# Where four low-order weight parts are subtracted: VectorE's convolutions or GpSimd

### Which function is being tuned?

```python
h = rmsnorm(x, g_mix_pre[l]) * (1.0 + sc_m) + sh_m
p = h @ w_in                       # 1024 x 2816: hyena 3x256 | q, k, v 3x512 | LRU 2x256
...
def hyena_mixer(p, conv_w, conv_b, filt, hy_bias):
    u = conv_centred(p, conv_w, conv_b)
    v, x1, x2 = jnp.split(u, 3, axis=-1)
    k_f = hyena_filters(L, *filt)
    z = v
    for n, gate in enumerate((x1, x2)):
        z = gate * (fft_conv(z, k_f[:, n]) + hy_bias[n] * z)
    return z
...
y = jnp.concatenate([y_hy, y_na, y_lru], axis=-1) @ w_out
```

### Which lines change?

Four subtractions, of keys 0, own gate 1 (the second convolution's gate at the core's own tokens), queries 1 and keys 3, leave GpSimd's list and are made by VectorE inside `convolve`: one behind the later stages of each convolution and one in the middle of the products with the filter (row 4 of 8, behind a wait until VectorE's earlier operations have ended). They count on a semaphore of their own (`llod`), and the readers of `w_lo` and the SyncE queue pick the right one by `split_weights`. Two counters of the spectrum that always rose together (`kv_rd`, `kv_ok`) become one.

```diff
--- before.py
+++ after.py
@@ -116,6 +116,7 @@
 LAST = [max(j for j, job in enumerate(JOBS) if job[0] == fi) for fi in range(len(FEATS))]
 MOD_JOB = [j for j, job in enumerate(JOBS) if job[0] == MOD]
 SEQ_JOBS = FIRST[len(SEQ_FEATS)]
+DVE_RESTS = tuple(FEATS.index(feat) for feat in (("k", 0), ("h2", 1), ("q", 1), ("k", 3)))
 WIN_TURN_BEFORE = {3: 0, 4: 1}
 GATES_AFTER = {7: 0, 8: 1, 10: 2, 11: 3}
 ACT_ONLY = SEQ_JOBS
@@ -414,11 +415,12 @@
         late_out = nc.dram_tensor("late_out", (4, D), F32, kind="Internal").ap()
         spec = nc.dram_tensor("spec", (2, RAD, P, 2, HY), F32, kind="Internal").ap()
         lraw_ld = [sem("lraw_ld0"), sem("lraw_ld1")]
+        llod = sem("llod")
         lfree = [sem("lfree0"), sem("lfree1")]
         lhi, llo, ljob, x_r, k_bias, e_lod = [sem(n) for n in ("lhi", "llo", "ljob", "x_r", "k_bias", "e_lod")]
         kraw_ld = [sem("kraw_ld0"), sem("kraw_ld1")]
-        khi, klo, kjob, kv_rd, kv_ok, k_acc, e_hi, e_lo, x_lod = [
-            sem(n) for n in ("khi", "klo", "kjob", "kv_rd", "kv_ok", "k_acc", "e_hi", "e_lo", "x_lod")]
+        khi, klo, kjob, kv_rd, k_acc, e_hi, e_lo, x_lod = [
+            sem(n) for n in ("khi", "klo", "kjob", "kv_rd", "k_acc", "e_hi", "e_lo", "x_lod")]
         f1_ps, f1_cp, f1_ev, p_ok, v_ok, i2_ps = [sem(n) for n in ("f1_ps", "f1_cp", "f1_ev", "p_ok", "v_ok", "i2_ps")]
         row_ok, half_ps = sem("row_ok"), sem("half_ps")
         w3_ok, h_hi, h_lo, h_ld, k_norm = [sem(n) for n in ("w3_ok", "h_hi", "h_lo", "h_ld", "k_norm")]
@@ -538,6 +540,14 @@
 
             return ps[:, 2 * e:2 * e + 2, :].rearrange("p a b -> p (a b)")[:, HALF - WIN:HALF + CTX]
 
+        def split_weights(engine, fi):
+
+            made = sum(f <= fi for f in DVE_RESTS)
+            if fi in DVE_RESTS:
+                engine.wait_ge(llod, made)
+            else:
+                engine.wait_ge(llo, fi + 1 - made)
+
         def evacuated(engine, j):
 
             engine.wait_ge(lfree[j % 2], j // 2 + 1)
@@ -572,7 +582,7 @@
             def lat_raw(fi):
 
                 if fi >= 2:
-                    sp.wait_ge(llo, fi - 1)
+                    split_weights(sp, fi - 2)
                 f = TILE_OF[FEATS[fi][0]] + FEATS[fi][1]
                 sp.dma_start(raw[:, fi % 2, :].rearrange("p (k n) -> p k n", n=P), w_in[:, :, f * P:(f + 1) * P]).then_inc(lraw_ld[fi % 2], 16)
 
@@ -603,7 +613,7 @@
             def spectrum_store(n):
 
                 m, ri = n // 2, PART[n]
-                sp.wait_ge(kv_ok, n + 1)
+                sp.wait_ge(kv_rd, n + 1)
                 for side, j in enumerate((PLUS[m], MINUS[m])):
                     for o in range(2):
                         sp.dma_start(spec[o, j, :, ri, :], kev[:, n % 2, side, o * HY:(o + 1) * HY]).then_inc(ks_out[n % 2], 16)
@@ -1210,7 +1220,8 @@
             for fi in range(3, len(FEATS)):
                 if fi == len(FEATS) - 2:
                     late_columns()
-                lat_rest(fi)
+                if fi not in DVE_RESTS:
+                    lat_rest(fi)
 
 
             pool.wait_ge(ljob, len(JOBS))
@@ -1395,7 +1406,6 @@
                 dve.tensor_tensor(kev[:, n % 2, 0], ktmp[:], ps[:, 2 * (n % 2) + 1, :], ALU.add)
                 link(dve.tensor_tensor(kev[:, n % 2, 1], ktmp[:], ps[:, 2 * (n % 2) + 1, :], ALU.subtract))
                 dve.nop().then_inc(kv_rd, 1)
-                dve.nop().then_inc(kv_ok, 1)
 
             spectrum_out(0)
             lam_series()
@@ -1624,6 +1634,9 @@
                     if o and j:
                         dve.wait_ge(dchain, link.n - 1)
                         dve.nop().then_inc(row_ok, 1)
+                    if j == RAD // 2:
+                        dve.wait_ge(dchain, link.n)
+                        lat_rest(DVE_RESTS[2 * o + 1])
                     if j + 1 < RAD:
                         products(j + 1)
                     else:
@@ -1647,11 +1660,19 @@
                     out[PAIRS[i][0]] = s[i]
                 return out, (x[PAIRS[1][0]], x[PAIRS[2][0]], x[PAIRS[3][0]])
 
+            def lat_rest(fi):
+
+                b = fi % 2
+                dve.wait_ge(lhi, fi + 1)
+                dve.wait_ge(ljob, LAST[fi - 2] + 1)
+                dve.tensor_tensor(w_lo[:, b, :], raw[:, b, :], w_hi[:, b, :].bitcast(F32), ALU.subtract).then_inc(llod, 1)
+
             def convolve(o):
 
                 lists = first_rows(o)
                 first_stage(o, lists)
                 w, free = later_stages(lists, ((80, 81), (86, 87), (88, 89)) if o else ((80, 81), (0, 1), (2, 3)), -1)
+                lat_rest(DVE_RESTS[2 * o])
                 by_filter(o, w, free)
                 if o:
                     FX_ROWS[1] = w
@@ -2003,7 +2024,7 @@
                 for k in range(KT):
                     for n, x in enumerate((hi, lo)):
                         pe.matmul(dst, w_hi[:, b, k * P:(k + 1) * P], x[:, k, a:z], start=k == 0 and n == 0, stop=False)
-                pe.wait_ge(llo, fi + 1)
+                split_weights(pe, fi)
                 for k in range(KT):
                     ins = pe.matmul(dst, w_lo[:, b, k * P:(k + 1) * P], hi[:, k, a:z], start=False, stop=k == KT - 1)
                 ins.then_inc(ljob, 1)
```

### Where does the old version spend its time?

One profiled execution on the slowest core, in us unless ns is written; L12 is line 12 of the kernel. 1 busy time (PEld: TensorE's weight loads), 2 busy tenths in 40 slices (PEclk: granted clock), 3 DMA queues, 4 the chain that ended last, 5 costly groups with the idle time before them and its releaser, 6 DMA issues.

```text
span 571.5 us, 7017 instructions; the slowest of 8 cores (563.5 to 571.5 us)
## 1 busy us (share of the span) xinstructions
PE 495.1 (87%) x2660; PEld 390.6 (68%) x2660; DVE 401.1 (70%) x541; ACT 278.2 (49%) x420; POOL 234.5 (41%) x102
## 2 busy tenths in 40 slices
PE   2498799997999998899729899919989959999995
PEld 0233478787985767688628688719977848888883
DVE  3789746882296678998999046990347575687996
ACT  1666476753229767133203213202347755685963
POOL 0374215760281112122693320694135514445552
PEclk9999699998999999799959798655876868899998
DMA  7599955735211113698815983305596698999960
GB/s 196 174 290 326 310 154 151 222 101 137 68 37 38 37 38 91 200 287 264 256 44 160 282 257 116 109 1 148 187 315 249 205 326 270 314 306 281 316 264 37
DMA packets 77356, 108.02 MB, mean 189 GB/s; under 512 B 4923, under 2 KB 51561, under 8 KB 77195
## 3 DMA queue, kind: packets, MB, share of 16 engines
q1 hardware_dynamic: 76195, 103.73, 58.7%
q10 hardware_dynamic: 1128, 3.85, 2.2%
HBM read 102.57 MB, written 4.73 MB: 188 GB/s over the span
## 4 chain that ended last, share of the span: by engine, by line
PE 62%; POOL 9%; DVE 7%; DMA 7%; ACT 2%; SPq 1%; issue 1%; DVEq 0%
PE ps L2005 15%; PE ps L2186 14%; POOL w_lo L1143 9%; PE ps L2008 8%; DVE wb_lo L497 5%; PE ps L2021 3%; PE ps L1895 3%; PE ps L2082 3%; PE ps L2048 2%; PE ps L1882 2%; PE ps L1902 2%; DMA wb<-in_w_out 2%; DMA xin_w<-in_x_win 2%; DMA lada<-in_ada_w 1%; PE ps L2087 1%; PE ps L2060 1%
## 5 line engine op out<-in xcount | busy, mean ns | idle before, releaser
L1143 POOL TENSOR_TENSOR w_lo<-raw,w_hi 128x1024 fp32r<-128x1024 f32 x22 | 97.4, 4429 | 146.4 <-ACT w_hi L879 146.4
L497 POOL TENSOR_TENSOR wb_lo<-wb,wb_hi 128x1024 fp32r<-128x1024 f32 (+1 forms) x23 | 61.2, 2664 | 68.7 <-ACT wb_hi L1030 68.7
L497 DVE TENSOR_TENSOR wb_lo<-wb,wb_hi 128x1024 fp32r<-128x1024 f32 (+1 forms) x57 | 74.1, 1358 | 6.3 <-ACT wb_hi L1030 6.2
L1030 ACT ACTIVATE wb_hi<-wb 128x1024 fp32r<-128x1024 f32 (+1 forms) x80 | 73.0, 985 | 10.0 <-DMA wb<-in_ffn_w_down 4.6
L2005 PE MATMUL ps<-ha_hi,w_hi 128*128 128x512 f32 (+3 forms) x176 | 64.8, 376 | 3.4 <-DVE p_xr L1445 2.9
L2005 PE MATMUL ps<-ha_lo,w_hi 128*128 128x512 f32 (+3 forms) x176 | 63.1, 366 | 0.0
L2008 PE MATMUL ps<-hw_hi,w_lo 128*128 128x384 f32 (+2 forms) x128 | 25.1, 345 | 28.7 <-POOL w_lo L1143 28.7
L2005 PEld LDWEIGHTS ps<-ha_hi,w_hi 128*128 128x128 f32 x176 | 37.6, 214 | 11.1 <-issue 4.1
L2008 PEld LDWEIGHTS ps<-hw_hi,w_lo 128*128 128x128 f32 x128 | 22.1, 219 | 29.7 <-POOL w_lo L1143 29.7
L2005 PE MATMUL ps<-hw_hi,w_hi 128*128 128x384 f32 (+2 forms) x128 | 40.8, 338 | 0.2 <-ACT qT L886 0.2
L2005 PE MATMUL ps<-hw_lo,w_hi 128*128 128x384 f32 (+2 forms) x128 | 39.8, 331 | 0.0
(11 more groups left out here) (290 smaller groups left out, 1128.4 us busy)
## 6 DMA issues: line engine op xcount, KB each, us to landing
wb<-in_ffn_w_gu SPq DMA_DIRECT2D x10, 2048.0 KB, 11.0
lada<-in_ada_w SPq DMA_DIRECT2D x32, 512.0 KB, 5.9
raw<-in_w_in SPq DMA_DIRECT2D x22, 512.0 KB, 6.3
wb<-in_ffn_w_down SPq DMA_DIRECT2D x5, 2048.0 KB, 12.3
ada<-in_ada_w SPq DMA_DIRECT2D x4, 2048.0 KB, 21.9
raw<-in_ktab SPq DMA_DIRECT2D x8, 512.0 KB, 6.9
spec<-kev SPq DMA_DIRECT2D x32, 128.0 KB, 2.2
kf<-spec SPq DMA_DIRECT2D x16, 256.0 KB, 8.0
```

Source lines behind the costliest of these rows:

```text
L497: engine.tensor_tensor(piece(i, p, wb_lo), piece(i, p, wb), piece(i, p, wb_hi).bitcast(F32), ALU.subtract).then_inc(signal, 1)
L1030: act.activation(piece(i, p, wb_hi), piece(i, p, wb), ACT.Copy).then_inc(wp_hi, 1)
L1143: pool.tensor_tensor(w_lo[:, b, :], raw[:, b, :], w_hi[:, b, :].bitcast(F32), ALU.subtract).then_inc(llo, 1)
```

### How long did it take before?

| what | value |
|---|---|
| device time, 3 runs | 572.64, 575.15, 607.11 us; median 575.15 |
| profiled execution, span of the slowest core (core 4) | 571.5 us |
| spans of the 8 cores in it | 563.5 to 571.5 us |
| TensorE (PE) busy | 495.1 us, 87% |
| VectorE (DVE) busy | 401.1 us, 70% |
| ScalarE (ACT) busy | 278.2 us, 49% |
| GpSimd (POOL) busy | 234.5 us, 41% |
| chain that ended last, by engine | PE 62%, POOL 9%, DVE 7%, DMA 7%, ACT 2% |

### What was predicted before the run?

TensorE was taken to wait for GpSimd subtractions that VectorE keeps out; 11.5 us from the first convolution plus 3.5 from the second, less about 1, gave 14 us, from about 574 to 560.5 us, likely range 554.5 to 567.

### Faster or slower?

The edit saved 3.1% of the run time.

The changed kernel took 558.0 us in the median of 5 runs (554.0 to 559.1), against 575.2 for the kernel before. The ratio of the two kernels is 0.969, 95% interval 0.962 to 0.975: faster by 3.1%, 17 to 18 us. The forecast was 560.5 us within 554.5 to 567.

What follows compares the result with a forecast made beforehand.

Steps and rivals of the forecast that it cites:

- Keys 0 done by 281 us, own gate 1 near 291, keys 1 let in at the drain near 297, queries 0 missing it and TensorE at the inverse near 319: First convolution: keys 0 ends by 281.0 us on VectorE, TensorE's inverse starts about 319 against 330.7, giving 11 to 12 us.
- Keys 1 waits 7.4 us in the kernel before: First convolution before the change: keys 1, staying on GpSimd, was said to wait 7.4 us because VectorE keeps GpSimd out.
- the sum: Whole kernel: 11.5 + 3.5 = 15 us gained in the two convolutions, less about 1, giving 14 us.
- GpSimd gets through only where VectorE drains: Both convolutions: GpSimd's subtraction enters only at VectorE's drains, where two sums take 2.45 us or more instead of 0.42.
- The second convolution: a new wait of some 6 us for queries 1, keys 3 still 3 to 5 us earlier: Second convolution: TensorE waits some 6 us for queries 1, yet keys 3 comes at about 379 to 381 against 384.1.
- VectorE pays 5 us and gets it back: VectorE: four added operations cost 5 us, about regained because fewer GpSimd subtractions break into its work.
- About 1 us lost to transfers and a slower TensorE clock: Whole kernel: about 1 us taken off the gain for transfers and a slower TensorE clock once idle time is gone.
- the last term: End of the forecast's sum: the loss of about 1 us for transfers and a slower TensorE clock.

### Why was the prediction right, and which steps were mis-sized?

The main cause: while VectorE runs its two-input operations one behind the other, GpSimd's subtraction does not start, and TensorE stands waiting for it. In the kernel before, a subtraction that takes 2.4 us alone took 19.6 us for keys 0 and 22.3 us for keys 3, and TensorE stood 14.0 and 13.0 us for them. From the chain that ended last, and two of VectorE's operations beside the first one:

```profile
276.63 19.64 POOL w_lo L1143
...
361.73 22.27 POOL w_lo L1143
```

```profile
279.65 0.68 DVE L1605 TENSOR_TENSOR fx<-fx,kf 128x512 f32<-128x512 f32 x1
280.25 0.68 DVE L1610 TENSOR_TENSOR fx<-fx,kf 128x512 f32<-128x512 f32 x1
```

Each VectorE operation starts 0.08 us before the one ahead of it ends (280.25 against 279.65 + 0.68). A drain is a place where VectorE waits until all its earlier operations have ended. With all four subtractions left on GpSimd and VectorE merely drained at the four places, the kernel took 545.8 and 550.8 us, against 555.5 and 558.7 for the change and 568 to 576 for the kernel before on the same chip. So what the change cures is the exclusion, and the shorter operation on VectorE (1.2 us) is not needed for the gain.

The Trainium skill, "SBUF — State Buffer", section "Who interferes with whom", says that a VectorE instruction with two inputs in SBUF contends with a GpSimd instruction that reads SBUF, and that whoever issues first holds the shared ports for the whole instruction while the other blocks. That one engine blocks the other wholly the trace confirms, in both directions: the VectorE sum of 0.42 us took 2.47 beside GpSimd's operation. But GpSimd was not let in when one VectorE instruction ended: for keys 0 it waited through some 17 us of them, until a drain. There the measurement decides.

Point by point:

- *Keys 0 done by 281 us, own gate 1 near 291, keys 1 let in at the drain near 297, queries 0 missing it and TensorE at the inverse near 319.* Right on the slowest core (core 6), in part by luck: keys 0 was done at 281.7, own gate 1 at 291.7, and the inverse began at 320.0, but keys 1 reached GpSimd only at 297.0 and not near 293, 0.3 us before VectorE's first operation behind the drain. Up to the inverse transform the cores where queries 0 missed the drain gained 10.7 us in the mean (8 on core 6 by itself, 10.5 from the slowest core before to the slowest after), against 11 to 12 forecast. On the four other cores queries 0 did not have to wait for the end of the stages, and they gained 17 us there. These cores were sized too low, but the slowest core is one of the first group, so the metric kept the smaller gain.
- *Keys 1 waits 7.4 us in the kernel before.* Misread: 7.4 us is the whole operation, of which 2.4 are its own and 5 the wait. No term of the sum hangs on it.
- *GpSimd gets through only where VectorE drains.* Too strict. On core 3 of the changed kernel keys 1 and queries 0 ran almost undelayed in the middle of VectorE's work, and a VectorE sum was held up in their place:

```profile
290.71 2.48 POOL L1153 TENSOR_TENSOR w_lo<-raw,w_hi 128x1024 fp32r<-128x1024 f32 x1 [24.11 <-ACT w_hi L889]
299.14 2.84 POOL L1153 TENSOR_TENSOR w_lo<-raw,w_hi 128x1024 fp32r<-128x1024 f32 x1 [5.94 <-ACT w_hi L889]
```

```profile
290.28 0.69 DVE L1615 TENSOR_TENSOR fx<-fx,kf 128x512 f32<-128x512 f32 x1
290.88 2.60 DVE L1626 TENSOR_TENSOR fx<-fx 128x256 f32<-128x256 f32 x1
```

  On cores 5 and 7 keys 1 took 2.4 and 2.5 us, in the products too. An operation that had begun to wait stayed out until the next drain or the end of the stages, but one that arrived at a lucky instant did not wait. What makes the instant lucky no run here shows.
- *The second convolution: a new wait of some 6 us for queries 1, keys 3 still 3 to 5 us earlier.* Right: 7.5 us, and 3.4 us less from the inverse to keys 3 (53.3 to 49.9). The wait for queries 1 is not added to that for keys 3 but taken out of it: with queries 1 alone back on GpSimd the 7.5 us went and the wait for keys 3 grew from 1.9 to 12.0 us, so that the stretch was 1.1 us shorter.
- *VectorE pays 5 us and gets it back.* Right. The four operations took 1.21, 1.23, 1.22 and 3.25 us, the last one because GpSimd had taken the drain ahead of it. From the last operations of the stages to the last sum of the products it was nevertheless 22.0 us in both convolutions, against 21.8 before, since GpSimd held up fewer of the sums.
- *About 1 us lost to transfers and a slower TensorE clock.* This is the step that failed, in its sign: behind the keys 3 products 5.1 us were gained (187.4 us before, 182.3 after, slowest core against slowest core), and the granted clock rose. Core 4 before, then core 4 and the slowest core 6 after, from the keys 3 products to the end of the projection and from there to the end (window in us, its length, busy time of PE, PEld, DVE, ACT and POOL, then the granted share of the clock, the DMA share and GB/s):

```profile
384.00:409.00 25.00, 24.72 (x131) 24.46 (x132) 2.79 (x2) 4.24 (x9) 8.31 (x8) 0.65 0.57 169
...
409.00:571.00 162.00, 145.84 (x754) 121.17 (x753) 117.96 (x147) 107.22 (x160) 71.03 (x35) 0.86 0.78 258
```

```profile
370.00:388.00 18.00, 17.25 (x130) 16.96 (x130) 6.66 (x15) 4.25 (x9) 6.89 (x7) 1.00 0.61 211
...
389.00:549.00 160.00, 137.01 (x750) 111.69 (x750) 133.51 (x147) 106.91 (x159) 67.06 (x35) 0.95 0.80 261
```

```profile
370.00:392.00 22.00, 21.50 (x133) 21.13 (x133) 6.22 (x14) 4.45 (x10) 7.76 (x8) 0.80 0.64 183
392.00:552.00 160.00, 137.93 (x750) 112.46 (x750) 134.42 (x147) 106.92 (x160) 67.17 (x35) 0.94 0.78 262
```

  Before, the 13 us stand was followed by 25 us at a mean of 0.65 of full speed (2.4 GHz), with products of 384 columns in 2.93 us for eight. After, the stand was 1.9 us on this core, the products took 1.67 us and the clock was full. Core 4 shows it at its strongest: on the other cores before, this stretch took 21.9 to 23.3 us at 0.71 to 0.77, and on core 6 after, whose stand was 4.7 us, 21.9 us at 0.80. In the medians over the cores the two stretches together became 2.9 + 2.0 = 4.9 us shorter, where 1 us of loss was forecast. The 2.0 us in the tail cannot be put down to the change, since the clock there also differs between cores that run one kernel at one time: with drains alone the tail took 158 and 160 us on two cores at 0.98 and 0.94, and 162 to 165 us on the six others at 0.84 and 0.85.

So the forecast of 14 us was some 4 us short of the measured 17 to 18. From the slowest core before to the slowest after, in the two profiled executions, it is 19.3 us: 10.5 up to the inverse (11 to 12 forecast), 3.6 from there to keys 3 (3 to 5 forecast), and 5.1 behind it, where 1 us of loss was forecast. The order of the waits and what ends each was as forecast on the slowest core; the last term was not.

### What carries over to other kernels?

If a GpSimd operation shows a duration many times its usual one, lay it beside VectorE's timeline: where it ends with a gap in VectorE's work, the cure may be a gap at the right moment rather than moving the work. A drain cost VectorE some 2 us here, only when GpSimd used it, and drains alone beat moving the four operations by 9 us, because a moved operation waits for its place in VectorE's order: on one core the high part of keys 3 was ready at about 350.5 us, its place on VectorE came at 366.9, and GpSimd got in at the drain at 357.3. Whether an earlier place on VectorE would have done as well was not run. Count overlapping waits once: taking away TensorE's wait of 7.5 us for queries 1 shortened the stretch to keys 3 by 1.1 us.

### What did the runs show of the hardware?

GpSimd, once it waited, was passed over for a whole run of two-input VectorE operations that overlap by 0.08 us each (22 us for keys 3, against 2.4 alone), and a drain, which leaves 0.04 us between two of them, let it in. VectorE then waits in its turn: 2.76 us for an operation of 0.68.
